# A hybrid attention block on eight cores: gates, bias rows and masks a tick earlier in the per-tick queues, squares and late sums on other ticks

## Chip, cores and metric

One Trainium2 chip (trn2), all 8 NeuronCores. The program runs on every core without communication between them; the sequence is split, so that each core writes 256 of the 2048 output rows. The metric is the device time of the slowest core in microseconds (us), as the median over runs.

## The reference, cut to what is computed

One transformer layer in float32, sequence 2048, width 1024, and then a final RMSNorm:

```python
mod = silu(c) @ w_ada + b_ada                      # six vectors of 1024
h = rms_norm(x, g_norm_mix) * (1 + scale_a) + shift_a
proj = h @ w_in                                    # qa ka va | qb kb vb f_logit
log_f = log_sigmoid(f_logit + b_forget)
ya = swa_sink_attention(qa, ka, va)                # group A: 8 heads, window of 2 chunks of 64
yb = forgetting_attention(qb, kb, vb, log_f)       # group B: 8 heads, causal,
                                                   # logit[t,s] = q.k/8 + F[t] - F[s], F = cumsum(log_f)
x = x + gate_a * (concat(rms_norm(ya), rms_norm(yb)) @ w_out)
h = rms_norm(x, g_norm_ffn) * (1 + scale_f) + shift_f
x = x + gate_f * (swiglu(h @ w_gate_up) @ w_down)
out = rms_norm(x, g_final)
```

Group B needs keys, values and forget gates of all 2048 rows. Every core computes them for itself; only its queries are its own 256 rows.

## The kernel before, in words

**Number format.** Each float32 operand of a large product is split into a high part (rounded to the fp32r format) and a low part (the rest). A product is three matmuls: high by high, high by low, low by high (`split_product`, lines 85 to 87). So each weight panel and each half group of x is made three times: raw, high part by ScalarE (L1056 for panels, "hl" for x), low part by GpSimd (L732 for panels, L763 for x).

**Stages.** `stage_mix` computes the modulation, the projections and both attentions. After it come the output projection, the feed-forward part and the final norm; the diff does not touch their instructions. The mix stage takes the first 400 us or so of the span.

**Ticks.** Class `Plan` lays the mix stage out in numbered ticks. A tick holds one dense job on TensorE, which is one bank of PSUM of projection work, and around it the pieces of the attention. The first 5 ticks are jobs of the opening. Then come four groups of 512 keys and values, 16 jobs each, which begin at the ticks `base` = 5, 21, 37 and 53: four v jobs, four k jobs, four v, four k. Job n stands in tick n. What else belongs to a tick is an item in `extra` (work) or `loads` (DMAs):

- "sq" and "rs": ScalarE squares a tile of 128 tokens (L1037, `square`) with a row sum, and after four such tiles takes the root of their mean (L1044 to 1050, `root`). "nw" is a Newton step on VectorE (L1278). "rt" on TensorE turns four columns of the result into rows by transposes (L819, `rows_of_rstd`). "st" loads a token tile (L611, `load_st`), which waits for the square of the tile that held the buffer before; there are three buffers.
- "G": TensorE sums the logarithms of the forget gates, VectorE copies the sums to SBUF, "nf" writes them to DRAM (L698, four DMAs), and "bias" reads two of those rows back, spread over the 128 partitions (L648, `load_bias`), 512 KB each, into one of three buffers. A unit of attention adds its bias to the scores.
- "mask" loads the causal mask of a group. "mk": GpSimd adds it to a bias (L774, two operations), for those units whose keys may lie ahead of the queries.
- "w": high and low part of a weight panel (two operations of 128x512 or 128x528 on GpSimd). "raw" loads the panel (L623).
- "t1", "h32", "hl": one half of a group of x on its way: GpSimd multiplies by the root (L755), ScalarE applies the modulation (L1170), ScalarE copies the high part, GpSimd subtracts it (L763). Half n = 9 is the last; its second half of tiles is i = 1.
- "lp", "late_in", "L": three of the six modulation vectors are worked out here. VectorE adds 24 tiles of w_ada, each times its column of silu(c), to the sum `late_sum` (L1565, 128x1024 each, numbered 0 to 23, eight to a vector). They use the same three token buffers. After each eight "L" takes column sums on TensorE (L792).

**Units.** The attention is 32 units: 8 of group A, numbers 0 to 7, then 8, 8, 4 and 4 of the four groups of B. A unit goes through fixed ticks after its start: scores on TensorE (L937), add of the bias with a minimum on VectorE (L1373), exponential on ScalarE, transposes (L954), split, product with v_b (L974), a sum of the parts on VectorE into out_t (L1406, "R"), and a combine on TensorE (L983, "C"). The units of groups 0 and 1 start every second tick from `base` + 8; those of groups 2 and 3 start at `base` + 9, 11, 15 and 17.

**What sets the order.** `plan.items` is one list over all ticks. Each engine walks it and issues its own part in order; semaphores do the rest. So the place of an item in the list is its place in the queue of its engine. SyncE issues the loads in this order too, each with its own wait, and a load that has to wait holds up all those behind it. Within a tick the order is: evictions of the job before ("ev"), R, Y, G, L, rt, then transposes, scores, the job, products, combine, splits, logits, exponentials, then `extra`, then `loads`:

```python
out += extra[k] + loads[k]
```

An eviction of a job is a high part by ScalarE (L1191 for a k or v job) and then a low part by VectorE (L1538 for a v job).

## Time and profile before

| what | value |
|---|---|
| median of 3 runs | 662.22 us (651.55 to 664.84) |
| the profiled execution, device time | 654.64 us |
| its span, first to last instruction of the slowest core (core 0) | 652.9 us |
| spans of cores 0 to 7 | 652.9, 647.2, 651.1, 642.6, 650.7, 640.4, 644.8, 651.7 us |
| TensorE busy (PE) | 588.8 us, 90% |
| VectorE busy (DVE) | 408.5 us, 63% |
| ScalarE busy (ACT) | 326.0 us, 50% |
| GpSimd busy (POOL) | 242.9 us, 37% |
| moved by DMA | 124.79 MB, 191 GB/s in the mean |

The profile is one execution, recorded by the hardware on the slowest core; busy time is that of the instructions themselves, so what is left of the span is idle time. PE is TensorE's matmuls, PEld its weight loads, SP is SyncE. PEclk is the granted clock of TensorE as a share of the full 2.4 GHz: 1.00 is 2.4, 0.50 is 1.2 GHz. A row of the timeline begins with the start and the busy time of some equal instructions in a row; at its end stands in brackets how long the engine was idle ahead of it, and whose instruction it had waited for. "xN" is the number of instructions.

### The profile page before, as it was taken

To read this page: it belongs to the slowest core of one execution; us is meant where nothing else is said; L and a number is where in the kernel's file an instruction comes from. 1 tells how busy PE (TensorE), PEld (TensorE's weight loads), DVE (VectorE), ACT (ScalarE), POOL (GpSimd) and SP (SyncE) were. 2 spreads that over 40 slices of the span, in tenths; PEclk is the share of its full clock that TensorE was granted. 3 is DMA by queue.
4 is the path that set the end of the run, shared out by engine and by line. 5 is a ranking of instruction groups with operands and counts; after the bars stand their busy time and mean duration, and the time that the engine had idled before them with its cause. 6 is when DMAs were issued, how large, how long until landed. Compare 5 with 4: busy or idle time off the path is not lost. (4 is left out here: it accounts for less than half of the span.)

```text
span 652.9 us, 10138 instructions; the slowest of 8 cores (640.4 to 652.9 us)
## 1 busy us (share of the span) xinstructions
PE 588.8 (90%) x3717; PEld 531.8 (81%) x3717; DVE 408.5 (63%) x841; ACT 326.0 (50%) x610; POOL 242.9 (37%) x173
## 2 busy tenths in 40 slices
PE   3398978987999999999979999598999999999995
PEld 2398877877898889988878898487899999987884
DVE  1796597753589499576856346755646666554435
ACT  3135667776675566456444334546544443354301
POOL 1264440474797757857274445208000000000000
PEclk9685898998899999899998999899999999999998
DMA  7999648466777777715352352097745766568101
GB/s 223 337 316 321 186 162 260 146 168 222 242 207 258 232 274 211 226 66 180 98 194 97 103 198 106 0 292 226 256 158 179 244 226 193 164 231 338 41 2 64
DMA packets 46695, 124.79 MB, mean 191 GB/s; under 512 B 3710, under 2 KB 23606, under 8 KB 45494
## 3 DMA queue, kind: packets, MB, share of 16 engines
q1 hardware_dynamic: 46646, 124.15, 58.1%
q8 instruction: 30, 0.49, 0.3%
q14 instruction: 19, 0.16, 0.1%
HBM read 123.02 MB, written 1.11 MB: 190 GB/s over the span
## 5 line engine op out<-in xcount | busy, mean ns | idle before, releaser
L732 POOL TENSOR_TENSOR w_lo<-w_raw,w_hi 128x512 fp32r<-128x512 f32 (+1 forms) x64 | 87.8, 1399 | 117.5 <-ACT w_hi L1056 117.5
L1959 DVE TENSOR_TENSOR o_lo<-o_raw,o_hi 128x3072 fp32r<-128x3072 f32 (+2 forms) x22 | 67.4, 3064 | 34.1 <-ACT o_hi L1861 34.1
L85 PE MATMUL o_bank<-o_hi,in_t_hi 128*128 128x384 f32 (+1 forms) x256 | 84.5, 330 | 3.7 <-DVE in_t_lo L2004 3.0
L87 PE MATMUL o_bank<-o_hi,in_t_lo 128*128 128x384 f32 (+1 forms) x256 | 82.4, 322 | 0.0
L86 PE MATMUL o_bank<-o_lo,in_t_hi 128*128 128x384 f32 (+1 forms) x256 | 82.3, 322 | 0.0
L85 PE MATMUL p_acc<-w_hi,h_halves 128*128 128x264 f32 (+1 forms) x256 | 77.7, 304 | 2.7 <-DVE v_b L1538 2.7
L1861 ACT ACTIVATE o_hi<-o_raw 128x3072 fp32r<-128x3072 f32 (+2 forms) x24 | 61.3, 2557 | 29.2 <-PE o_bank L87 24.7
L87 PE MATMUL p_acc<-w_hi,h_halves 128*128 128x264 f32 (+1 forms) x256 | 74.7, 292 | 0.0
L86 PE MATMUL p_acc<-w_lo,h_halves 128*128 128x264 f32 (+1 forms) x256 | 74.5, 291 | 0.0
L85 PE MATMUL p_acc<-h_halves,w_hi 128*128 128x512 f32 (+1 forms) x184 | 66.2, 360 | 0.3 <-DVE y L1427 0.3
L86 PE MATMUL p_acc<-h_halves,w_hi 128*128 128x512 f32 (+1 forms) x184 | 62.9, 342 | 0.0
L87 PE MATMUL p_acc<-h_halves,w_lo 128*128 128x512 f32 (+1 forms) x184 | 62.7, 341 | 0.0
L1373 DVE CUSTOM_DVE_ANT_0 prob<-p_sc,bias 128x512 f32<-128x512 f32 (+1 forms) x64 | 37.3, 620 | 36.2 <-POOL bias L774 28.6
L85 PEld LDWEIGHTS p_acc<-w_hi,h_halves 128*128 128x128 f32 x256 | 50.6, 198 | 9.1 <-issue 4.0
L1198 ACT ACTIVATE pt<-p_tp 128x512 fp32r<-128x512 f32 x56 | 33.5, 597 | 48.9 <-PE p_tp L954 48.9
L85 PEld LDWEIGHTS o_bank<-o_hi,in_t_hi 128*128 128x128 f32 x256 | 48.3, 189 | 4.8 <-issue 3.7
L86 PEld LDWEIGHTS p_acc<-w_lo,h_halves 128*128 128x128 f32 x256 | 50.6, 198 | 0.0
L87 PEld LDWEIGHTS p_acc<-w_hi,h_halves 128*128 128x128 f32 x256 | 50.5, 197 | 0.0
L86 PEld LDWEIGHTS o_bank<-o_lo,in_t_hi 128*128 128x128 f32 x256 | 48.4, 189 | 0.0
L87 PEld LDWEIGHTS o_bank<-o_hi,in_t_lo 128*128 128x128 f32 x256 | 48.3, 189 | 0.0
L1209 ACT ACTIVATE prob<-prob,at_max_neg 128x512 f32<-128x512 f32 (+1 forms) x64 | 42.1, 661 | 12.3 <-DVE at_max_neg L1393 9.3
L1543 DVE TENSOR_TENSOR pt<-p_tp,pt 128x512 fp32r<-128x512 f32 x56 | 38.4, 686 | 11.5 <-ACT pt L1198 11.3
(240 smaller groups left out, 1428.1 us busy)
## 6 DMA issues: line engine op xcount, KB each, us to landing
o_raw<-in_w_gate_up SPq DMA_DIRECT2D x12, 1536.0 KB, 9.0
w_raw<-in_w_pan SPq DMA_DIRECT2D x24, 512.0 KB, 4.5
bias<-nf_rows SPq DMA_DIRECT2D x24, 512.0 KB, 7.1
tokens<-in_w_ada SPq DMA_DIRECT2D x24, 512.0 KB, 6.4
o_raw<-in_w_down SPq DMA_DIRECT2D x7, 1536.0 KB, 7.9
ada<-in_w_ada_mix SPq DMA_DIRECT2D x16, 512.0 KB, 14.4
tokens<-in_x_tok SPq DMA_DIRECT2D x15, 512.0 KB, 8.8
x_half<-in_x_half SPq DMA_DIRECT2D x7, 1024.0 KB, 8.5
```

Source lines behind the costliest of these rows:

```text
L85: nc.tensor.matmul(out, a_hi, b_hi, start=first, stop=False)
L86: nc.tensor.matmul(out, a_hi, b_lo, start=False, stop=False)
L87: return nc.tensor.matmul(out, a_lo, b_hi, start=False, stop=last)
L732: last = nc.gpsimd.tensor_tensor(w_lo[:, slot, rows, 0:w], raw_part(n)[:, rows, :], f32(w_hi[:, slot, rows, 0:w]), ALU.subtract)
L1198: nc.scalar.activation(pt[q % 2][:, :, 0, :], tp[q % 2][:, :].rearrange("p (j q) -> p j q", q=P), ACT.Copy)\
L1209: nc.scalar.activation(prob[u % 2][:, hd, 0:w], prob[u % 2][:, hd, 0:w], ACT.Exp, bias=m_neg[:, u, hd:hd + 1], scale=-1.0, accum_out=dn[:, ...
L1373: last = nc.vector.tensor_tensor_reduce(out=prob[u % 2][:, hd, 0:w], in0=sc[hd][:, 0:w], in1=bias[u % 3][:, hd, 0:w], scale=1.0, scalar=-4 ...
L1543: nc.vector.tensor_sub(pt[q % 2][:, :, 1, :], tp[q % 2][:, :].rearrange("p (j q) -> p j q", q=P), f32(pt[q % 2][:, :, 0, :])).then_inc(E[" ...
L1861: nc.scalar.activation(hi, whole, ACT.Copy).then_inc(w_hi_ready, 1)
L1959: nc.vector.tensor_sub(lo, whole, f32(hi)).then_inc(w_lo, 1)
```

## The change

The program computes the same. Line numbers of the changed file differ by up to 10; those given here are of the file before, but for rows of the changed kernel's order. What is edited:

- Squares of groups 3 and 4 (eight token tiles, one in a tick) start at `base[0]` + 4 and + 9 in place of + 3 and + 7, so that they no longer overlap; their transposes into rows ("rt") move from + 9 and + 12 to + 11 and + 16.
- Gates, forget rows and biases: "G", "nf" and the first "bias" loads of each group stand at `base` + 5 in place of + 6. In SyncE's loads of that tick the forget rows come first, then biases and mask, then what else there is (panels, token tiles, x, w_ada tiles).
- The mask has its own buffer in place of a part of `late_sum`'s, so that the mask of group 0 is loaded at tick 2, without a wait for the products of group A.
- "mk" stands two ticks ahead of its unit for all but the first pair of heads, and first among the items of its tick, so ahead of the panels' low parts on GpSimd.
- Late sums: the first eight start at `base[0]` + 16 (before + 14), the next at `base[1]` + 9 (+ 7), the last at `base[2]` + 2 (+ 10). The load of the gate biases is issued at `base[2]` + 3 (before `base[3]`), with a wait for an earlier half of x.
- The low part of half 9, i = 1 is made by VectorE in one operation of 128x1024 in place of two of 128x512 on GpSimd.
- The statistics of y share the tiles of the statistics of x.

```diff
-        for g, first in {2: base[0] - 1, 3: base[0] + 3, 4: base[0] + 7}.items():
+        for g, first in {2: base[0] - 1, 3: base[0] + 4, 4: base[0] + 9}.items():
...
-        self.rt_at = {1: 1, base[0] + 4: 2, base[0] + 9: 3, base[0] + 12: 4}
-
-        self.gates_at = {base[g] + 6: g for g in range(NG)}
+        self.rt_at = {1: 1, base[0] + 4: 2, base[0] + 11: 3, base[0] + 16: 4}
+
+        self.gates_at = {base[g] + 5: g for g in range(NG)}
...
-            loads[base[g] + 6].append(("nf", g))
-            loads[base[g] + 6 + 2 * (g == 0)].append(("mask", g))
+            loads[base[g] + 5 if g else 2].append(("mask", g))
...
-                extra[at[u] - 1].append(("mk", u))
+                extra[at[u] - (2 if p else 1)].insert(0, ("mk", u))
...
-        loads[base[0] + 12].append(("late0", 0))
-        loads[base[3]].append(("gate_bias", 0))
-        for v, first in enumerate((base[0] + 14, base[1] + 7, base[2] + 10)):
+        loads[base[0] + 14].append(("late0", 0))
+        loads[base[2] + 3].append(("gate_bias", 0))
+        for v, first in enumerate((base[0] + 16, base[1] + 9, base[2] + 2)):
...
-                when = max(when, base[g] + 6)
+                when = max(when, base[g] + 5)
             loads[when].append(("bias", u))
+        for g in range(NG):
+            first = [item for item in loads[base[g] + 5] if item[0] in ("bias", "mask")]
+            loads[base[g] + 5] = [("nf", g)] + first + [item for item in loads[base[g] + 5] if item not in first]
...
-    mask = at("mask", [P, GROUP], offset=a_at + D * 4)
+    mask = at("mask", [P, GROUP])
...
-                    else:
-                        sp.wait_ge(E["p_done"], plan.first_piece[8])
...
-                    sp.wait_ge(E["h_lo_slow"], 2 * (plan.NH - plan.FAST))
+                    sp.wait_ge(E["h_lo_slow"], 2 * slow_index(plan.NH - 2) + 2)
...
+                    if (n, i) == (plan.NH - 1, 1):
+                        continue
...
+                elif item == ("hl", plan.NH - 1, 1):
+                    n = plan.NH - 1
+                    hh, hl, w = h_parts(n)
+                    rows = slice(DT // 2, DT)
+                    dve.wait_ge(E["h_hi_slow"], 2 * slow_index(n) + 2)
+                    nc.vector.tensor_sub(hl[:, rows, :], xs[n % 2][:, rows, :], f32(hh[:, rows, :])).then_inc(E["h_lo_slow"], 1)
```

**SyncE around the forget rows of group 0.** In the kernel before, `nf_rows<-forget_bias` are the four writes, bias2, bias0 and bias1 behind them those of units 8, 9 and 10; w_raw1 and w_raw2 are panels 6 and 7, and the first tokens1 is token tile 11:

```order
L611 DMA tokens0_61<-in_x_tok 128x1024
L611 DMA tokens1_62<-in_x_tok 128x1024
L623 DMA w_raw1_101<-in_w_pan 128x1024
L623 DMA w_raw2_102<-in_w_pan 128x1024
L611 DMA tokens2_63<-in_x_tok 128x1024
L611 DMA tokens0_61<-in_x_tok 128x1024
L698 DMA nf_rows<-forget_bias_111 8x128 x4
L648 DMA bias2_75<-nf_rows 128x1024
L648 DMA bias0_73<-nf_rows 128x1024
L648 DMA bias1_74<-nf_rows 128x1024
L623 DMA w_raw0_100<-in_w_v01 128x1056
```

In the changed kernel, the same place:

```order
L613 DMA tokens0_61<-in_x_tok 128x1024
L700 DMA nf_rows<-forget_bias_111 8x128 x4
L650 DMA bias2_75<-nf_rows 128x1024
L650 DMA bias0_73<-nf_rows 128x1024
L650 DMA bias1_74<-nf_rows 128x1024
L625 DMA w_raw1_101<-in_w_pan 128x1024
L625 DMA w_raw2_102<-in_w_pan 128x1024
L613 DMA tokens1_62<-in_x_tok 128x1024
L613 DMA tokens2_63<-in_x_tok 128x1024
L625 DMA w_raw0_100<-in_w_v01 128x1056
L613 DMA tokens0_61<-in_x_tok 128x1024
```

In the first piece the rows of tokens are tiles 10, 11, 12 and 13, in the second 10 ahead of the forget rows and 11, 12 and 13 behind them. So the forget rows and the three biases now go out ahead of panels 6 and 7 and of token tile 11.

**GpSimd around the mask of unit 26**, which is in bias2, the row `bias2_75<-bias2_75,mask_108` behind those of units 24 (bias0) and 25 (bias1); in the kernel before:

```order
L774 TENSOR_TENSOR bias0_73<-bias0_73,mask_108 128x512 x2
L774 TENSOR_TENSOR bias1_74<-bias1_74,mask_108 128x512 x2
L732 TENSOR_TENSOR w_lo_99<-w_raw0_100,w_hi_98 128x4x128 x2
L732 TENSOR_TENSOR w_lo_99<-w_raw1_101,w_hi_98 128x528 x2
L732 TENSOR_TENSOR w_lo_99<-w_raw2_102,w_hi_98 128x528 x2
L774 TENSOR_TENSOR bias2_75<-bias2_75,mask_108 128x512 x2
L763 TENSOR_TENSOR h_halves_68<-x_half1_58,h_halves_68 128x512 x2
```

In the changed kernel:

```order
L776 TENSOR_TENSOR bias0_73<-bias0_73,mask_108 128x512 x2
L732 TENSOR_TENSOR w_lo_99<-w_raw2_102,w_hi_98 128x4x128 x2
L776 TENSOR_TENSOR bias1_74<-bias1_74,mask_108 128x512 x2
L732 TENSOR_TENSOR w_lo_99<-w_raw0_100,w_hi_98 128x4x128 x2
L776 TENSOR_TENSOR bias2_75<-bias2_75,mask_108 128x512 x2
L732 TENSOR_TENSOR w_lo_99<-w_raw1_101,w_hi_98 128x528 x2
L732 TENSOR_TENSOR w_lo_99<-w_raw2_102,w_hi_98 128x528 x2
L776 TENSOR_TENSOR bias0_73<-bias0_73,mask_108 128x512 x2
```

The mask of unit 26 stood behind three panels' low parts and stands now between the first of them and the other two; that of unit 24 (the first pair of the group) keeps its tick.

## Rows read from the trace of the kernel before

**Rows 1.** The list of cores.

```profile
core 0: 652.9 us, clock 0.947
core 1: 647.2 us, clock 0.943
```

**Rows 2.** The page, part 2: granted clock of TensorE in 40 slices, in tenths.

```profile
PEclk9685898998899999899998999899999999999998
```

**Rows 3.** Timeline of TensorE: start us, us, engine line, operation, [idle before <-releaser].

```profile
142.07 0.55 PE L983 MATMUL p_acc<-halves,out_t 128*128 128x64 f32 x4
...
145.80 0.39 PE L85 MATMUL p_acc<-w_hi,h_halves 128*128 128x256 f32 x1 [2.73 <-DVE v_b L1538]
...
162.28 1.08 PE L819 MATMUL p_acc<-ident,stat_rstd 128*128 128x128 f32 x4 [3.67 <-DVE stat_rstd L1278]
...
217.16 1.84 PE L792 MATMUL p_acc<-ones,late_sum 128*128 128x1 f32 x16
...
342.41 1.11 PE L983 MATMUL p_acc<-halves,out_t 128*128 128x64 f32 x4 [3.83 <-DVE out_t L1406]
```

**Rows 4.** Windows: us, busy us (x) of PE PEld DVE ACT POOL, PEclk, DMA share, GB/s.

```profile
123.98:128.15 4.17, 4.17 (x27) 3.58 (x26) 2.17 (x7) 4.17 (x12) 4.17 (x5) 1.00 0.29 98
147.30:150.70 3.40, 3.40 (x18) 3.22 (x16) 0.00 (x0) 1.71 (x3) 1.58 (x2) 0.50 1.01 356
161.00:167.80 6.80, 5.53 (x19) 4.09 (x20) 4.21 (x13) 3.94 (x9) 1.93 (x2) 0.50 0.88 216
224.40:260.10 35.70, 34.35 (x258) 31.14 (x257) 31.00 (x64) 22.73 (x51) 24.08 (x16) 1.00 0.78 245
274.70:310.50 35.80, 35.80 (x250) 31.68 (x249) 23.93 (x67) 19.39 (x42) 24.06 (x20) 1.00 0.33 114
341.90:348.70 6.80, 6.29 (x27) 5.21 (x28) 3.58 (x9) 4.08 (x10) 6.29 (x5) 0.50 0.01 2
```

**Rows 5.** Timeline of VectorE.

```profile
154.65 0.42 DVE L1538 TENSOR_TENSOR v_b<-p_acc,v_b 128x256 fp32r<-128x256 f32 x1 [7.35 <-ACT v_b L1191]
...
337.88 0.69 DVE L1373 CUSTOM_DVE_ANT_0 prob<-p_sc,bias 128x512 f32<-128x512 f32 x1 [5.92 <-POOL bias L774]
```

**Rows 6.** Timeline of ScalarE.

```profile
134.10 1.04 ACT L1037 ACTIVATE tokens<-tokens 128x1024 f32<-128x1024 f32 x1
...
136.09 1.08 ACT L1170 ACTIVATE x_half<-x_half,mod,a_mix 128x256 f32<-128x256 f32 x2
...
153.20 1.06 ACT L1037 ACTIVATE tokens<-tokens 128x1024 f32<-128x1024 f32 x1 [4.16 <-DMA tokens<-in_x_tok]
```

**Rows 7.** Timeline of GpSimd.

```profile
329.02 6.25 POOL L732 TENSOR_TENSOR w_lo<-w_raw,w_hi 128x528 fp32r<-128x528 f32 x4 [2.99 <-ACT w_hi L1056]
```

**Rows 8.** Timeline of SyncE, whose rows are the issues of DMAs.

```profile
130.82 1.37 SPq L698 DMA_DIRECT2D nf_rows<-forget_bias  x4
...
137.83 1.28 SPq L648 DMA_DIRECT2D bias<-nf_rows  x3
...
141.01 2.19 SPq L611 DMA_DIRECT2D tokens<-in_x_tok  x2
...
212.83 1.33 SPq L698 DMA_DIRECT2D nf_rows<-forget_bias  x4
```

**Rows 9.** Instructions of line 1565: duration ns min/median/max, first and last start us.

```profile
L1565 DVE SCALAR_TENSOR_TENSOR late_sum<-tokens,c_act,late_sum x21: 1273/1730/2370, 181.3 to 353.3; 128x1024 f32<-128x1024 f32 x21
```

**Rows 10.** Landings: biases issued from 137.83, tiles from 141.01, group 1's biases from 219.8.

```profile
DMA to landing us min/median/max: 6.2/10.0/11.9
...
DMA to landing us min/median/max: 12.2/12.3/12.5
...
DMA to landing us min/median/max: 7.0/9.4/11.7
```

**Rows 11.** Core 1: timeline of TensorE, then a window (columns as in Rows 4).

```profile
156.02 0.62 PE L819 MATMUL p_acc<-ident,stat_rstd 128*128 128x128 f32 x4 [2.21 <-DVE stat_rstd L1278]
...
156.90:160.30 3.40, 3.40 (x12) 2.19 (x11) 2.48 (x6) 2.52 (x4) 1.50 (x2) 0.50 0.90 353
```

2 lines of the change are left out of this document (1 added, 1 removed).

## The prediction

> **What bounds the kernel now.** I read the list of cores first: the run ends with the slowest of eight, core 0 at 652.9 us, with core 1 at 647.2 [rows 1]. The page gives TensorE 588.8 us of 652.9, so what can be won is its idle time and the time at half clock. The granted-clock row shows where that is: dips in the opening, then one near slice 9, one in slice 10, one in slice 16 and one in slice 21 [rows 2]. The timeline of TensorE names the waits ahead of them [rows 3]: 2.73 us before job 14 for VectorE's v_b, 3.67 us before the transposes of the statistics, 3.83 us before the combine of unit 25 for out_t. The windows put the clock at 0.50 (1.2 of 2.4 GHz) for 3.4, 6.8 and 6.8 us behind these three [rows 4], each time after a stretch with TensorE idle.
>
> Then I followed each wait through the other engines. VectorE stood 7.35 us for ScalarE's v_b and, later, 5.92 us for a masked bias of GpSimd [rows 5]. ScalarE's delay was a 4.16 us wait for a token tile [rows 6]. GpSimd masked unit 26's bias only behind four low parts of panels, which ran from 329.02 for 6.25 us [rows 7]. SyncE's queue is the last link: the forget rows go out at 130.82, but the first bias that reads them only at 137.83 [rows 8].
>
> **The change, term by term**, in core 0's times.
>
> (a) Masks ahead of panels. The mask of unit 26 now stands ahead of these four, where GpSimd sat idle for 2.99 us [rows 7]; its two operations take 3.1 at the same row's pace (6.25 for four), so it ends near 329, and VectorE comes to it at 337.88 - 5.92 = 332.0. VectorE's wait goes and with it TensorE's 3.83 us [rows 3, 5]. The 6.8 us at half clock behind it cost 3.4 [rows 4]. Together -7.2 us. Little takes its place: the late sums have left this stretch, and the low half of x that VectorE takes over stands behind the sum of unit 25. I price that subtraction at 1.3 us, as the one late-sum step that VectorE does alone (1.273 at least, [rows 9]); it waits for ScalarE's high part but nothing on TensorE waits for VectorE at that moment. Without this cover it costs 0 to 3 us.
>
> (b) Gates, bias rows and mask of group 0 a tick earlier. A tick here is 4.17 us [rows 4]. The forget rows leave near 126.7 instead of 130.8, where the DMA engines are busy for 0.29 of the time [rows 4], and the biases follow near 129.1, not 137.8: four issues take 1.37 [rows 8], and I estimate 1 us for the landing with little in front. The statistics' fourth transposes move from tick 17 to tick 21. So the waits of 2.73 and 3.67 us in their old form go, with half of 3.4 and 6.8 us of clock: -11.5 us.
>
> (c) What this moves. SyncE has one queue, and the biases now stand ahead of panels 6 and 7 and of token tile 11, which before went out before them. ScalarE squares tile 11 in tick 12, and comes to it at 136.3 (the square of 134.10, which is one of an earlier tile then, the x part, 1.08, and no root between them, [rows 6]). Six such loads (three biases, a panel, two token tiles) took from 137.83 until 12.5 us behind the issue at 142.3, so 17.0 us, to land [rows 8, 10]. From 129.1 that makes 146.1. The lower end goes by the 356 GB/s of a stretch with the queue full [rows 4]: 3.15 MB in 8.8 us, so some 139.4 with the first load's start. Square and root of a group take 136.09 - 134.10 = 2.0 us on ScalarE [rows 6], the high part of k_b 0.7, the low part and the sum of unit 7 on VectorE 0.7 each (as operations of this size do, [rows 5]). Only then can combine 7 run on TensorE, which stands at 142.07 now [rows 3]: 4.1 us behind the landing, a wait of 1.5 to 8.2 us. I take 6.0, nearer to the same six loads than to the best rate. A wait of 3.67 us was followed by 6.8 us at half clock, so 3.4 more, and ScalarE then has one square more per tick in ticks 14 to 17: 1.0. Term: +10.4 us (range 1.5 to 12.6).
>
> The Trainium skill, DMA: Bandwidth & Descriptors, section "Queues, rings and completion order", says that completion is not in order for one issuing engine, since a later transfer on fewer DMA engines can finish before an earlier one. The longest landings here are those issued last (6.2 to 11.9 for the three biases, 12.2 and 12.5 for the tiles behind them, [rows 10]), so for these 512 KB tiles the order holds. By its "HBM-per-NC limit" of about 358 GB/s tile 11 would land as at the lower end, an estimate of 1.5 us for the wait in place of 6.0 and a sum 4.5 us lower; the rows with a full queue at 356 GB/s agree with that figure as a peak, and the 17.0 us say that this place does not reach it.
>
> (d) The same in group 1. The forget rows of group 1 leave about 4.2 us before 212.83 [rows 8], at 208.6, and the biases 3 us later; behind them stand two panels and a 1 MB x half before the w_ada tile of late-sum step 7: with the mask in front 3.9 MB. The third bias of group 1 landed 11.7 us behind its issue with five loads (2.6 MB) under way [rows 10], so 3.9 MB take 17.5 us at that pace and 11 at 356 GB/s: the tile lands between 222.6 and 229.1. Its column sums stand two ticks behind 217.16 [rows 3] now, near 226, and need the tile, a late-sum step of 1.3 to 2.4 us [rows 9] and an eviction of 0.7. That is a wait of 0 to 6.2 us; I take 3.5, and 2.5 for the clock. What goes is 1.3 us of small waits in that stretch: TensorE is busy 34.35 of 35.70 us [rows 4]. Term: +4.7 us (range -1.3 to +8.3).
>
> (e) Late sums 16 to 23 move from ticks 47 to 54 into 39 to 46. There VectorE is busy 23.93 of 35.80 us [rows 4]. Eight steps at 1.27 us bring 34.1, which fits; at 2.2, 41.5, which does not. The stretch with the same eight steps in group 1 stood at 31.00 of 35.70 and cost TensorE 1.35 us [rows 4]. GpSimd is busy 24.06 us of that stretch, so both kinds will occur: at the median 1.73 [rows 9] it is 37.8 of 35.8. I take 2.0 us of waits and 0.5 of clock: +2.5 us. The upper end: eight steps at 2.37 and 2.6 us for a tile that is late behind group 2's biases make 45.5 of 35.8, so 9.7, and 3.4 of clock: 13.1 (range 0 to 13.1).
>
> The Trainium skill, SBUF — State Buffer, section "Who interferes with whom", says that a VectorE instruction with two SBUF inputs and a GpSimd one that reads SBUF exclude each other, the second waiting until the first has finished. The spread from 1.273 to 2.370 us for one form agrees. By it, with GpSimd busy 24.06 of 35.80 us, VectorE has no room in ticks 39 to 46, and term (e) goes towards 13.1 in place of 2.5: that is rival B, which rests on the rows alone. The same rule speaks against giving VectorE the low part of x, where GpSimd makes one at the same time.
>
> **Sum.** 652.9 - 7.2 - 11.5 + 10.4 + 4.7 + 2.5 = 651.8, and the 1.7 us that lie around the span (654.64 less 652.9) make 653.5; I say 653. Core 1 lost less before: 2.21 us where core 0 has 3.67, half of 3.4 us of clock, nothing before job 14 [rows 11], in all 3.9. With the same new terms it comes to 647.2 - 3.9 - 7.2 + 10.4 + 4.7 + 2.5 = 653.7, so the cores draw together and no core is far below the slowest. The profiled execution, 654.64, is 1.1% below the median of the three runs, 662.22, and near their lowest, 651.55; so the forecast may read up to 1.2% higher in a median taken like that one.
>
> **Rivals.** A: the new queue order costs nothing. Tile 11 and w_ada tile 7 land in time because the gates' earlier rows find an empty queue, and (c) to (e) vanish. Then core 0 ends at 634 and core 1 decides: 647.2 - 3.9 - 7.2 = 636.1, so 638 us. For it: the DMA engines are 0.29 busy in the tick from 123.98 [rows 4]; against: the 17.0 us, and the 4.16 us for which ScalarE waited for just such a tile [rows 6]. B: slower. VectorE becomes the bound in ticks 39 to 46, since most late steps meet GpSimd there, while (c) and (d) stand at their upper ends: 652.9 - 18.7 + 12.6 + 8.3 + 13.1 = 668.2, so 670 us. It decides once VectorE's work in that stretch exceeds some 38 us. For it: 23.93 us are taken before the steps come; against: the stretch in group 1 cost 1.35 us. C: the change does not do what it says at 338: the mask is early, but the combine of unit 25 then waits for the next thing on VectorE, the subtraction behind ScalarE's high part, as long as before. Then (a) gives nothing: 653.5 + 7.2, 661 us. Against it: the sum of unit 25 stands ahead of the subtraction.
>
> **How the numbers follow.** Forecast 0.52, A 0.22, B 0.15, C 0.11. A measurement of this kernel can tell about 2% from no change, that is 641.5 and 667.7. Faster takes A but for its upper edge, and the low edge of the forecast: 0.25. Slower takes most of B and an edge of C: 0.13. The rest, 0.62, is within. The forecast's own range, with (c) from 5 to 12, (d) from 0 to 9 and (e) from 0 to 6, is 641 to 661; the range given reaches over most of A and half of B, 637 to 665.
>
> **What would show it.** Right: no wait before the combine of unit 25; ScalarE waiting 4 to 10 us for a token tile near 137 and TensorE some 6 us before combine 7; TensorE waiting near 226 for the late sum, and VectorE for a tokens DMA; core spans within 5 us of one another. Wrong: ScalarE without a DMA wait in ticks 11 to 14 (rival A), or a stretch near 275 to 310 in which VectorE is busy over 95% and TensorE waits often (rival B).

## The result, and the profile after

The changed kernel took 662.93 us, the median of 4 runs (660.59 to 665.41); the kernel before took 651.55, 652.98, 662.22 and 664.84 us in the four runs beside it. Some runs of either kernel are slow ones, over 1.5% above the fastest of the same kernel or with a lower granted clock on part of the cores, and every ratio here compares fast runs alone, in this case 662.93 with 652.27 us, the median of the first two. The ratio is 1.0164, 95% interval 1.0098 to 1.023: the change made the kernel slower by 1.6%. In the later comparisons the kernel before stood at 652.3 to 652.8 us, so the 662.22 us of the first table was 1.5% too high as a base. In what follows 0.001 of a ratio is 0.65 us.

The profiled execution of the changed kernel took 660.59 us, its span 658.8 us, on core 1. The list of cores, two lines of eight:

```profile
core 0: 643.3 us, clock 0.947
core 1: 658.8 us, clock 0.946
```

Core 0, the slowest before [rows 1], is 9.6 us shorter than it was (3.8 us of this were there already at the combine of unit 0, at 103.80 in place of 107.58); core 1 is 11.6 us longer. So the comparison to make is core 1 with core 1; core 0 has the same waits in smaller form (2.56 us before combine 7, 0.62 before the column sums). The cores fall into two sets: 1, 3, 4 and 7 span 654.9 to 658.8 us, with 5.96 to 7.21 us of wait before combine 7 and 4.26 to 5.67 before the column sums; 0, 2, 5 and 6 span 640.1 to 649.9, with 2.44 to 4.31 and 0.62 to 3.04. The granted clock of core 1 in 40 slices:

```profile
PEclk9685998998999979989999999889999999999999
```

The row in [rows 2] is that of core 0. On core 1 the stretches at half clock between 110 and 390 us were, before the change, 3.4 us near 157, 3.4 near 256 and 6.8 near 334. Now the dips, counted from 0, stand in slices 9, 14 and 17. Ahead of each the timeline of TensorE on core 1 has a wait (the last brackets: us idle, and for whom):

```profile
120.16 0.50 PE L85 MATMUL p_acc<-h_halves,w_hi 128*128 128x512 f32 x1 [0.85 <-DVE rstd_rows L1287]
...
148.45 1.12 PE L985 MATMUL p_acc<-halves,out_t 128*128 128x64 f32 x4 [6.04 <-DVE out_t L1408]
...
229.80 3.54 PE L794 MATMUL p_acc<-ones,late_sum 128*128 128x1 f32 x16 [5.46 <-DVE k_b L1546]
...
277.01 0.73 PE L976 MATMUL p_o<-pt,v_b 128*128 128x256 f32 x4 [1.63 <-DVE out_t L1408]
...
295.98 0.41 PE L992 MATMUL p_acc<-upto,forget 128*32 128x128 f32 x2 [0.60 <-DVE forget L1472]
...
322.00 0.74 PE L976 MATMUL p_o<-pt,v_b 128*128 128x256 f32 x4 [2.71 <-DVE out_t L1408]
```

These answer to [rows 3] and [rows 11]. The wait of before on the transposes of the statistics does not occur, nor does the one before the combine of unit 25. In their place stand 6.04 us before the combine of unit 7, 5.46 us before the column sums of the first late vector, and 1.63, 0.60 and 2.71 us in group 2. The windows that answer to [rows 4] (us; busy us of PE, PEld, DVE, ACT, POOL; PEclk, DMA share, GB/s):

```profile
147.00:153.80 6.80, 5.35 (x24) 5.33 (x25) 6.16 (x25) 5.43 (x12) 4.97 (x4) 0.50 0.56 188
228.90:239.10 10.20, 9.30 (x44) 9.33 (x45) 6.03 (x18) 3.08 (x8) 7.42 (x6) 0.50 0.73 241
280.10:283.50 3.40, 3.40 (x15) 2.35 (x14) 2.60 (x6) 0.60 (x1) 3.14 (x3) 0.50 0.95 355
276.00:312.00 36.00, 34.38 (x224) 29.68 (x225) 27.99 (x69) 16.32 (x38) 28.21 (x20) 0.95 0.65 215
```

6.8, 10.2 and 3.4 us passed at 0.50 of the clock (1.2 GHz), each behind one of the waits. In the last window, the 36 us of group 2, VectorE is busy for 27.99 us: it has room.

What did the two long waits wait for? First SyncE's queue around tick 10, core 1, which answers to [rows 8]:

```profile
129.20 1.61 SPq L650 DMA_DIRECT2D bias<-nf_rows  x3
130.86 3.03 SPq L625 DMA_DIRECT2D w_raw<-in_w_pan  x2
133.93 1.57 SPq L613 DMA_DIRECT2D tokens<-in_x_tok  x2
```

The biases leave at 129.20, the two panels at 130.86, token tile 11 at 133.93. ScalarE, which squares that tile, answers to [rows 6]:

```profile
144.50 1.06 ACT L1039 ACTIVATE tokens<-tokens 128x1024 f32<-128x1024 f32 x1 [8.93 <-DMA tokens<-in_x_tok]
```

It stood 8.93 us for the tile. From the issue of the first bias to the use of tile 11, the sixth load, it took from 129.20 to 144.50, 15.3 us, and TensorE began combine 7 at 148.45, another 4 us later. The pace is not one pace. These are windows of core 1, from 1.8 us behind that issue, and then the first six of these microseconds on core 0, whose first bias left at 125.59 (columns as above):

```profile
131.00:137.00 6.00, 6.00 (x31) 5.01 (x32) 3.42 (x13) 4.34 (x8) 6.00 (x6) 1.00 0.79 171
137.00:144.50 7.50, 5.41 (x41) 4.63 (x39) 0.00 (x0) 0.00 (x1) 2.89 (x3) 1.00 1.02 397
```

```profile
127.39:133.39 6.00, 5.80 (x30) 4.82 (x30) 3.91 (x14) 4.67 (x8) 6.00 (x6) 1.00 0.94 312
```

While the bias rows come in, core 1 moved 171 GB/s and core 0 312; behind them both moved about 400. The same six microseconds ran at 152 to 171 GB/s on cores 1, 3, 4 and 7, where tile 11 was used 15.2 to 16.4 us behind the first bias, and at 251 to 317 on the other four, where that took 12.2 to 13.5. So the cores that decide the time are those whose bias rows came in slowly. Why they did on these four, no run shows. Then VectorE:

```profile
227.17 1.82 DVE L1573 SCALAR_TENSOR_TENSOR late_sum<-tokens,c_act,late_sum 128x1024 f32<-128x1024 f32 x1 [7.93 <-DMA tokens<-in_w_ada]
...
228.91 0.74 DVE L1546 TENSOR_TENSOR k_b<-p_acc,k_b 128x256 fp32r<-128x256 f32 x2
...
313.38 2.15 DVE L1573 SCALAR_TENSOR_TENSOR late_sum<-tokens,c_act,late_sum 128x1024 f32<-128x1024 f32 x1 [4.53 <-DMA tokens<-in_w_ada]
...
345.84 0.69 DVE L1375 CUSTOM_DVE_ANT_0 prob<-p_sc,bias 128x512 f32<-128x512 f32 x1 [0.25 <-PE p_sc L939]
```

VectorE stood 7.93 us for w_ada tile 7, the last of 3.9 MB issued in that tick, and 4.53 us for tile 21 behind the biases of group 2. It keeps its order, so the low part of k_b at 228.91 came late, and with it TensorE's next bank. The last row is the score of unit 26, the place of the 5.92 us of before [rows 5]: it waits 0.25 us, for the scores themselves. GpSimd had masked that bias in time (this answers to [rows 7]):

```profile
339.31 2.53 POOL L776 TENSOR_TENSOR bias<-bias,mask 128x512 f32<-128x512 f32 x2
342.74 5.18 POOL L732 TENSOR_TENSOR w_lo<-w_raw,w_hi 128x528 fp32r<-128x528 f32 x4 [0.90 <-ACT w_hi L1058]
```

### The profile page after: what moved, and what is told of

It reads as the page before. It is cut to its first block and busy times, and to the rows that moved or that the text cites. A ratio compares the mean times of both kernels' runs of the same rounds, so it can differ in the third digit from the quotient of the medians.

```text
span 658.8 us, 10137 instructions; the slowest of 8 cores (640.1 to 658.8 us)
## 1 busy us (share of the span) xinstructions
PE 589.7 (90%) x3717; PEld 533.9 (81%) x3717; DVE 411.9 (63%) x842; ACT 325.8 (49%) x610; POOL 242.1 (37%) x171
## 5 line engine op out<-in xcount | busy, mean ns | idle before, releaser
L85 PEld LDWEIGHTS p_acc<-w_hi,h_halves 128*128 128x128 f32 x256 | 51.4, 201 | 5.8 <-issue 4.3
L87 PEld LDWEIGHTS p_acc<-w_hi,h_halves 128*128 128x128 f32 x256 | 51.3, 200 | 0.0
L1211 ACT ACTIVATE prob<-prob,at_max_neg 128x512 f32<-128x512 f32 (+1 forms) x64 | 42.0, 661 | 10.4 <-DVE at_max_neg L1395 9.1
L738 POOL TENSOR_TENSOR w_lo<-w_raw,w_hi 128x512 fp32r<-128x512 f32 x18 | 28.1, 1584 | 43.3 <-ACT w_hi L1066 43.3
## 6 DMA issues: line engine op xcount, KB each, us to landing
ada<-in_w_ada_mix SPq DMA_DIRECT2D x16, 512.0 KB, 12.9
```

The costliest lines, as they stand in the source:

```text
L85: nc.tensor.matmul(out, a_hi, b_hi, start=first, stop=False)
L87: return nc.tensor.matmul(out, a_lo, b_hi, start=False, stop=last)
L738: nc.gpsimd.tensor_tensor(lo, open_raw(m).rearrange("p (t c) -> p t c", c=P), f32(hi), ALU.subtract)\
L1211: nc.scalar.activation(prob[u % 2][:, hd, 0:w], prob[u % 2][:, hd, 0:w], ACT.Exp, bias=m_neg[:, u, hd:hd + 1], scale=-1.0, accum_out=dn[:, ...
```

## The experiments

Six kernels start from the changed kernel, two from the kernel before, three from e7_heads_sums_old, which is one of the first six, and one from e11. "After" is the changed kernel; all ratios are to the kernel before.

| run | starts from | what is edited | ratio, 95% interval |
|---|---|---|---|
| the change | before | all | 1.0164 (1.0098 to 1.023) |
| e1_tile11_first | after | token tile 11 ahead of group 0's forget rows | 1.0026 (0.9996 to 1.0055) |
| e2_wada_first | after | w_ada tiles 7 and 21 ahead of the forget rows | 0.9971 (0.9934 to 1.0008) |
| e3_heads | after | both of these | 0.9886 (0.9857 to 0.9915) |
| e9_tile11_before_panels | after | tile 11 behind the biases, ahead of the panels | 1.0102 (1.0041 to 1.0163) |
| e4_sums_old | after | late sums at their ticks of before | 0.9971 (0.9928 to 1.0014) |
| e7_heads_sums_old | after | late sums at old ticks; tiles 11 and 9 ahead | 0.9848 (0.9821 to 0.9874) |
| e5_masks_only | before | masks ahead of panels | 1.0051 (1.0023 to 1.0078) |
| e10_masks_low_dve | before | masks ahead, VectorE makes the last low part | 0.9929 (0.9901 to 0.9957) |
| e8_low_gpsimd | e7 | GpSimd makes the last low part again | 0.9942 (0.9921 to 0.9963) |
| e11_masks_groups_2_3 | e7 | early masks in groups 2 and 3 alone | 1.0023 (0.9981 to 1.0065) |
| e12_x_first | e11 | x half 8 ahead as well | 0.9967 (0.9932 to 1.0001) |
| e13_best | e7 | x half 8 ahead as well | 0.9835 (0.9809 to 0.9861) |

**Is it the order of SyncE's queue?** The first run moves one load ahead of the forget rows, in tick 10; the second moves one in tick 26 and one in tick 42. The edit of the first, with `[("late_in", 7), ("late_in", 21)]` in place of the list for the second:

```diff
+            head = [item for item in [("st", 11)] if item in loads[base[g] + 5]]
             first = [item for item in loads[base[g] + 5] if item[0] in ("bias", "mask")]
-            loads[base[g] + 5] = [("nf", g)] + first + [item for item in loads[base[g] + 5] if item not in first]
+            loads[base[g] + 5] = head + [("nf", g)] + first + [item for item in loads[base[g] + 5] if item not in first + head]
```

> The changed kernel with one load moved: in SyncE's loads of tick 10 token tile 11 goes out ahead of the forget rows, biases and panels of group 0. Queue theory: tile 11 was late only because 2.6 MB stood ahead of it; ScalarE's wait of 8.9 us for it goes, with it TensorE's wait of 6.0 us before combine 7 and the 3.4 us that the 6.8 us at half clock cost. The waits near 224 (5.5 us) and 319 (2.7 us) stay. Core 1 some 649, the time about 9 us under the changed kernel's 662.9, so near 654, ratio to before about 0.995 to 1.00. Rival, bandwidth theory: the same bytes have to come in the same stretch, so the panel, a bias or tile 12 becomes late in its place; the gain is under 3 us and a DMA wait of over 4 us stays in ScalarE's or VectorE's rows between 130 and 165.

Measured 1.0026, just above the 0.995 to 1.00, and 9.0 us less than the changed kernel, as expected. TensorE's timeline on core 1, the slowest, has no wait between 131 and 214 us, and no time at half clock there. Something did become late in the tile's place, ScalarE's panel:

```profile
140.66 1.06 ACT L1059 ACTIVATE w_hi<-w_raw 128x1024 fp32r<-128x1024 f32 x1 [3.01 <-DMA w_raw<-in_w_pan]
```

but these 3.01 us cost TensorE nothing. The wait before the column sums stayed, at 5.90 us. On core 3 a wait of 3.01 us for out_t stands ahead of 180.57; the last section comes back to it.

> The changed kernel with two loads moved: w_ada tile 7 ahead of the forget rows in tick 26, w_ada tile 21 ahead of those in tick 42. Queue theory: VectorE's DMA waits of 7.9 us near 219 and 4.5 us near 309 go, with them TensorE's 5.5 us ahead of the column sums, 2.7 us near 319 and the half-clock time behind the first (10.2 us, cost 5.1): 13 us less than the changed kernel, about 650, ratio to before 0.985 to 0.995; the 6.0 us before combine 7 stay. Rival, VectorE theory: VectorE has too much work in ticks 37 to 46 whichever tile comes when, so waits of 1.6, 0.6 and 2.7 us stay and the gain is only the first, 10.6 us at most and 5.5 if the clock still falls.

Measured 0.9971, 12.6 us less than the changed kernel; 13 had been expected. The wait before the column sums is gone, the 2.71 us near 319 have become 0.60. The waits of 1.63 and 0.57 us in group 2 stayed, with 6.8 us at half clock behind the first, so that part of the VectorE theory holds. And combine 7 is as late as without this edit (core 5, the slowest):

```profile
146.77 1.12 PE L986 MATMUL p_acc<-halves,out_t 128*128 128x64 f32 x4 [7.06 <-DVE out_t L1409]
```

> The changed kernel with the three loads moved at once: token tile 11 ahead of the forget rows of group 0, w_ada tile 7 ahead of those of group 1, w_ada tile 21 ahead of those of group 2. Queue theory: the gains of the two single runs add up (1.0164 to 1.0026 and 1.0164 to 0.9971 of before), so 1.0164 - 0.0138 - 0.0193 = 0.983 of before, about 642 us; no wait of TensorE over 2 us between 120 and 400. Rival: the loads compete for the same stretch and the waits only move, ratio 0.993 or more.

Measured 0.9886: together the two moves are worth 0.0278 where their sum would be 0.0331. The two gains nearly add; the rival's 0.993 is outside the interval, and so is the 0.983. The expectation of no wait over 2 us was wrong too: on the slowest core, 2, TensorE waits 2.74 us for out_t near 178, with 6.8 us at half clock behind it, and on core 5 3.35 us. On these two cores (641.7 and 640.5 us) VectorE's first late-sum step lasted 6.92 and 7.14 us; on the other six, which span 637.6 us or less, it lasted 1.42 or 1.43. The last section shows the row. The 4.1 us between core 2 and the slowest of the six are as much as is missing, 0.0053 or 3.5 us.

**Is it the bytes ahead, or the issue?** Here tile 11 stays behind the biases, and only the two panels (1 MB) go behind it:

```diff
-            loads[base[g] + 5] = [("nf", g)] + first + [item for item in loads[base[g] + 5] if item not in first]
+            rest = [item for item in loads[base[g] + 5] if item not in first]
+            tile = [item for item in rest if item == ("st", 11)]
+            loads[base[g] + 5] = [("nf", g)] + first + tile + [item for item in rest if item not in tile]
```

> The changed kernel with token tile 11 behind the forget rows and the three biases of group 0, but ahead of panels 6 and 7. Before it stood behind both. In core 1 of the changed kernel tile 11 landed 15.3 us behind the issue of the first bias (129.2 to 144.5) as one of six loads, and TensorE began combine 7 another 4 us later. If loads are served mostly in the order of issue, so that the bytes ahead count, tile 11 lands some 10 us behind the first bias (four loads at the pace of six), near 139.4, and the wait of TensorE falls from 6.0 to about 1 us; time about 8 us less than the changed kernel, ratio 1.004. If all loads under way share the rate, the panels issued a microsecond behind it slow it as before: landing near 143 or later, a wait of 4 us or more, ratio 1.012 or more.

Neither number: 1.0102. SyncE and ScalarE on the slowest core, 6:

```profile
128.20 1.61 SPq L652 DMA_DIRECT2D bias<-nf_rows  x3
129.87 1.38 SPq L615 DMA_DIRECT2D tokens<-in_x_tok  x1
```

```profile
141.14 1.06 ACT L1041 ACTIVATE tokens<-tokens 128x1024 f32<-128x1024 f32 x1 [6.10 <-DMA tokens<-in_x_tok]
```

```profile
145.09 0.66 PE L987 MATMUL p_acc<-halves,out_t 128*128 128x64 f32 x4 [3.23 <-DVE out_t L1410]
```

The tile was issued 1.7 us behind the first bias and used 12.9 us behind it, where core 1 of the changed kernel took 15.3. Core by core that time is 10.2 to 13.6 us here and 12.2 to 16.4 there, 2.2 less in the mean: the 1 MB put behind the tile saved 2.2 us of the 5.1 that four loads at the pace of six would give. From issue to use it took 11.3 us, in the changed kernel 10.6. Two things are behind this. The pace is lowest while the bias rows come in (162 GB/s from 130 to 136 on core 6, 337 from there to the tile), and they stayed ahead of it. And later loads share the rate: at 262 GB/s core 1 of the changed kernel had moved 4.0 MB when it used the sixth load, and the six make 3.1. How the 2.9 us divide between the two is open. TensorE's wait is 3.23 us here, 3.1 to 4.4 on cores 1, 3, 5, 6 and 7 and 0.5 to 1.6 on the others, between the two forecasts on the cores that decide.

**Are the late sums too dense in group 2?**

```diff
-        loads[base[0] + 14].append(("late0", 0))
+        loads[base[0] + 12].append(("late0", 0))
-        for v, first in enumerate((base[0] + 16, base[1] + 9, base[2] + 2)):
+        for v, first in enumerate((base[0] + 14, base[1] + 7, base[2] + 10)):
```

> The changed kernel with the three late sums at their ticks of before (first steps at base[0] + 14, base[1] + 7, base[2] + 10, first loads at base[0] + 12). If the crowding of VectorE in ticks 39 to 46 is what costs, the waits of 1.6, 0.6 and 2.7 us near 275, 295 and 319 go, with 1.7 us of clock, in all 6.6. The column sums then no longer hang on the w_ada tile that is loaded behind the forget rows of group 1; queue theory: VectorE, in order, still waits some 5 us for a later tile at about tick 27 to 28, since one w_ada tile still stands behind 3.9 MB, so TensorE still waits 3 to 5 us within two ticks of it, total about 654. Rival: no wait there at all, then 10.6 us more go, total about 646.

Measured 0.9971, that is 12.6 us less than the changed kernel, between the 9 and the 17 that the two forecasts of 654 and 646 make. The waits near 275 and 319 are gone, the 0.6 us before the gates of group 2 are not, so these come from elsewhere. Nothing stands before the column sums. The w_ada tile of tick 26 is now tile 9, and VectorE waited 1.57 us for it, until 224.84. TensorE's next wait ends 14 us later (core 1):

```profile
238.97 0.74 PE L976 MATMUL p_o<-pt,v_b 128*128 128x256 f32 x4 [2.56 <-DVE out_t L1408]
```

It hangs on another thing, a masked bias, for which VectorE waited 2.64 us:

```profile
230.76 2.53 POOL L776 TENSOR_TENSOR bias<-bias,mask 128x512 f32<-128x512 f32 x2
```

```profile
233.42 0.69 DVE L1375 CUSTOM_DVE_ANT_0 prob<-p_sc,bias 128x512 f32<-128x512 f32 x1 [2.64 <-issue]
```

GpSimd was busy with a half of x for 6.98 us up to 230.79. So the late tile itself no longer reached TensorE, as the rival said, and the expected wait of 3 to 5 us for it did not come.

The next one has the late sums at their old ticks and the loads ahead (tile 11, and tile 9 in place of 7):

> The changed kernel with late sums at their ticks of before and with token tile 11 and the one w_ada tile of tick 26 (tile 9 in this order) ahead of the forget rows. If the crowding of VectorE by late sums in ticks 37 to 46 still costs (waits of 1.6, 0.6 and 0.6 us and 3.4 of clock stayed when tiles 7 and 21 came in time), this one is 3 to 5 us faster than the kernel that only moves the three loads: ratio 0.977. Rival: the late sums at their old ticks meet the bias rows and the low part of x near 236 and 333 (waits of 2.6 and 0.3 us) and the two are equal within 0.3%.

Measured 0.9848. That is 0.0038 or 2.5 us better than the run with moved loads alone, with intervals that overlap a little: the size is below the 3 to 5 us, and the 0.977 is missed. Even the sign shows little: the kernel with moved loads had the long first late-sum step on its slowest core, and this one has it on none (1.93 us at most). So whether the density of late sums costs anything once the tiles come in time is not shown.

**What are the early masks worth?** The kernel before with this one line:

```diff
-                extra[at[u] - 1].append(("mk", u))
+                extra[at[u] - (2 if p else 1)].insert(0, ("mk", u))
```

> The kernel before with one edit: the masking of biases stands two ticks ahead of its unit for all but the first pair of heads, and first in its tick. Theory: the wait of 3.8 us before the combine of unit 25 and the 3.4 us of half clock behind it go, on every core: 7.2 us less than before, ratio 0.989. Rival (my case C): the combine then waits for something else of VectorE as long as before, ratio 1.00. In group 0 the mask of group 0 still waits for its load behind the forget rows, so the waits between 143 and 162 stay as they are.

Measured 1.0051: slower, against my expectation. The wait of 3.8 us is gone from its place, and a larger one stands further on, 4.4 us on each of cores 0 to 4 and 7 (core 1 here; "issue" says that the profile shows no releaser):

```profile
351.77 0.36 PE L85 MATMUL p_acc<-w_hi,h_halves 128*128 128x264 f32 x1 [4.37 <-issue]
```

GpSimd in the same core shows what it waited for:

```profile
338.76 4.49 POOL L774 TENSOR_TENSOR bias<-bias,mask 128x512 f32<-128x512 f32 x2
343.21 2.55 POOL L763 TENSOR_TENSOR h_halves<-x_half,h_halves 128x512 fp32r<-128x512 f32 x2
345.71 3.52 POOL L732 TENSOR_TENSOR w_lo<-w_raw,w_hi 128x512 fp32r<-128x512 f32 x2
349.19 2.48 POOL L763 TENSOR_TENSOR h_halves<-x_half,h_halves 128x512 fp32r<-128x512 f32 x2
```

The masks of units 26 and 27 now run at 338.76, ahead of the low parts of the last half of x. Its second part ends at 349.19 + 2.48 = 351.67, and TensorE goes on at 351.77. The mask had only changed places with what TensorE needs next. By itself this swap loses nothing: 4.37 us and 3.4 at half clock stand in place of 3.84 and 6.8. What makes the kernel slower stands earlier. On core 1 (656.0 us, 647.2 before) the wait before the transposes of the statistics is 5.38 us, before the change 2.21; near 192 there is a new one of 1.33, near 232 one of 2.33 in place of 1.09 [rows 11]; and 6.8, 6.8 and 3.4 us at half clock replace 3.4 and 3.4. The wait near 190 is on all of these cores, the longer one near 230 on four of the six, the growth before the transposes on some only. What they come from is open.

> The kernel before with masks ahead and with the last low part of x made by VectorE, nothing else. Theory: the masks alone moved the wait of 3.8 us near 335 to one of 4.4 us near 347 for the low part of x on GpSimd; with VectorE making it both are gone: 5 to 7 us less than with masks alone, ratio to before 0.994 to 0.998 (masks alone: 1.0051; the small waits near 156, 190 and 231 that the masks brought in groups 0 and 1 stay). Rival: VectorE, which has late sums in these ticks, hands the low part over as late as GpSimd did, ratio 1.003 or more.

Measured 0.9929: with the low part on VectorE as well, the kernel gains 0.0122 or 8 us over the masks alone, a little more than the 5 to 7 expected, and 4.6 over the kernel before. VectorE and GpSimd in core 7, each with one part:

```profile
337.17 1.30 DVE L1499 TENSOR_TENSOR h_halves<-x_half,h_halves 128x1024 fp32r<-128x1024 f32 x1 [1.25 <-ACT h_halves L1180]
```

```profile
337.35 4.52 POOL L765 TENSOR_TENSOR h_halves<-x_half,h_halves 128x512 fp32r<-128x512 f32 x2
```

VectorE made its 128x1024 in 1.30 us; I had priced it at 1.3. GpSimd's two operations beside it and beside a late-sum step of 2.31 us took 4.52 us, where two take 2.5 in the run above. The opposite edit, in the kernel with moved loads and old late sums:

> As the kernel with moved loads and old late sums, but GpSimd makes the last low part of x again. Theory from the run with masks alone: the masks of units 26 and 27 stand ahead of this low part on GpSimd, it ends some 4 to 5 us later, and TensorE waits 4.4 us for it before the last k job of group 2, with 3.4 us at half clock: 5 to 6 us slower than with VectorE (0.008 to 0.009 in the ratio), on every core. Rival: the wait of 4.4 us came from the late sums or from something else in that kernel, and the low part on GpSimd costs under 1 us here.

Measured 0.9942 against 0.9848: 6.1 us slower, and the wait is back with its size.

```profile
340.22 0.56 PE L85 MATMUL p_acc<-w_hi,h_halves 128*128 128x264 f32 x1 [4.36 <-issue]
```

So the early masks and the low part on VectorE are one edit: the first without the second loses, with it wins.

**Should the early masks stay in groups 0 and 1?** The kernel with moved loads and old late sums still waits 1.3 to 2.7 us for GpSimd near 172 to 182. I took this for the same displacement.

```diff
-                extra[at[u] - (2 if p else 1)].insert(0, ("mk", u))
+                extra[at[u] - (2 if p else 1)].insert(0, ("mk", u)) if g >= 2 else extra[at[u] - 1].append(("mk", u))
```

> As the kernel with moved loads and old late sums (ratio 0.9848), but masks stand two ticks ahead only in groups 2 and 3; in groups 0 and 1 they have their place of before, one tick ahead and last. Theory: the waits of 1.3 to 2.7 us near 172 to 182 come from low parts of x and panels that stand behind an early mask on GpSimd, as the 4.4 us did in the run with masks alone; they go, with half of 3.4 us of clock: 3 to 4 us less, ratio 0.979. Rival: without the early masks VectorE waits for a bias of GpSimd in these groups again, as near 158 before, and the ratio is 0.985 to 0.99.

Measured 1.0023, 11.4 us slower than 0.9848: my theory fell, and the rival was too mild. GpSimd, VectorE and TensorE on the slowest core, 7:

```profile
162.12 5.04 POOL L756 TENSOR_TENSOR x_half<-x_half,rstd_rows 128x512 f32<-128x512 f32 x4 [3.02 <-DMA x_half<-in_x_half]
167.12 2.54 POOL L777 TENSOR_TENSOR bias<-bias,mask 128x512 f32<-128x512 f32 x2
169.62 5.07 POOL L733 TENSOR_TENSOR w_lo<-w_raw,w_hi 128x528 fp32r<-128x528 f32 x4
174.65 2.47 POOL L766 TENSOR_TENSOR h_halves<-x_half,h_halves 128x512 fp32r<-128x512 f32 x2
```

```profile
169.78 0.69 DVE L1376 CUSTOM_DVE_ANT_0 prob<-p_sc,bias 128x512 f32<-128x512 f32 x1 [5.46 <-issue]
...
171.01 6.66 DVE L1571 TENSOR_SCALAR late_sum<-tokens,c_act 128x1024 f32<-128x1024 f32 x1
```

```profile
178.66 1.22 PE L977 MATMUL p_o<-pt,v_b 128*128 128x256 f32 x4 [9.32 <-DVE out_t L1409]
```

The mask of unit 11, at 167.12, stands behind the multiplication of a half of x at 162.12, which takes 5.04 us. VectorE waits 5.46 us for that bias. Its next operation, the first tile of a late sum, lasts 6.66 us; then TensorE has waited 9.32 us for out_t. On the other seven cores this first step lasts 1.71 to 1.77 us and the same wait of TensorE is 3.8 us at most, so core 7 is not the case to explain. Core 1 is 12.2 us longer than in the kernel without this edit. Of these only 1.2 are there at the first column sums (211.28 in place of 210.05); at the second ones it is 9.7 (263.62 in place of 253.94). GpSimd and SyncE on core 1 in between:

```profile
210.45 2.51 POOL L777 TENSOR_TENSOR bias<-bias,mask 128x512 f32<-128x512 f32 x2
```

```profile
202.93 1.67 SPq L701 DMA_DIRECT2D nf_rows<-forget_bias  x4
212.98 0.36 SPq L706 DMA_DIRECT2D mask<-in_masks  x1
```

The load of group 1's mask waits for the last mask operation of group 0 (`sp.wait_ge(E["masked"], 4 * g)`), and everything behind it in SyncE's queue waits too: biases and panels leave 9 us later than in the kernel without this edit (213.44 in place of 204.51). GpSimd then waits 11.05 us for the high part of a panel, and TensorE 3.40 and 3.66 us near 225 and 240. So the early masks are needed in group 0 mostly because they release the loads of group 1; what stands ahead of the first column sums, GpSimd's long operations among it, made 1.2 us on this core. A kernel in which only the wait of that load is another was not run.

> As the run with early masks in groups 2 and 3 alone, and x half 8 (1 MB) ahead of the forget rows of group 1 in tick 26. Theory: near 219 GpSimd waits for this half, which lands some 14 us behind the biases, and the mask of unit 17 stands behind it, so VectorE waits 4.7 us for that bias and TensorE 2 to 4 us; with the half in time this wait goes: 2 to 4 us less than that run, ratio 0.974 to 0.977. Rival: the forget rows and biases come 3 us later behind 1 MB, so units 16 and 17 wait for their bias instead and nothing is gained.

> As the kernel with moved loads and old late sums (ratio 0.9848, early masks in all groups), with x half 8 ahead of the forget rows of group 1 as well. Between the two runs with early masks in groups 2 and 3 alone, this move was worth 0.0056. If it works the same way here, where GpSimd waits near 219 for this half and VectorE waits 4.7 us near 228 for the bias behind it, the ratio is 0.978 to 0.982. Rival: that gain came from the order of masks in those runs, and here the biases behind 1 MB more come late: 0.985 or more.

The edit of both adds `("x", 8)` to the loads ahead in tick 26. What it aims at is VectorE's wait on core 3 of the kernel with moved loads and old late sums:

```profile
228.16 0.69 DVE L1376 CUSTOM_DVE_ANT_0 prob<-p_sc,bias 128x512 f32<-128x512 f32 x1 [4.67 <-POOL bias L777]
```

Between the two kernels without early masks in groups 0 and 1 it was worth 0.0056 (0.9967 against 1.0023), with intervals that overlap; but on core 1 the half landed at 204.0 in place of 230.0, and the waits of TensorE near 225 and 238, which it was meant to remove, were 3.2 and 4.1 us as against 3.4 and 3.7. So the gain has another source, and my reason for it was wrong: in both kernels the mask load held the queue, and GpSimd waited 11.05 and 10.81 us for a panel before it came to that half. Between the two with all masks early it was 0.0013 (0.9835 against 0.9848), within the intervals, and a wait of 3.68 us stayed near 231 on the slowest core, 2. ScalarE, GpSimd and VectorE there:

```profile
216.93 1.06 ACT L1059 ACTIVATE w_hi<-w_raw 128x1024 fp32r<-128x1024 f32 x1 [2.32 <-DMA w_raw<-in_w_pan]
```

```profile
218.07 3.12 POOL L733 TENSOR_TENSOR w_lo<-w_raw,w_hi 128x512 fp32r<-128x512 f32 x2 [7.33 <-ACT w_hi L1059]
```

```profile
229.79 0.69 DVE L1376 CUSTOM_DVE_ANT_0 prob<-p_sc,bias 128x512 f32<-128x512 f32 x1 [5.47 <-POOL bias L777]
```

With the half of x in time, GpSimd waits in its place for the high part of a panel, which had been issued at 205.11 behind two biases; then come the low part, 6.00 us for the half of x, and only then the mask. So it is again a load displaced by bias rows. A kernel with that panel ahead was not run. Either of these two, at 0.984 to 0.985, beats both the kernel before and the changed one: 642.09 us against 652.82 in the same comparison.

## Why the prediction was wrong

The forecast of 653.0 us stood 1.4% below the 662.22 us then at hand and 0.3% below the profiled execution, so it said no change or slightly faster. It came out slower, 662.93 us: inside the range of 637 to 665, but 1.6% above the kernel before. The steps that failed are (d) and (e), both too small, and the base. The added terms were in core 0's times, and there the sum failed the other way: 651.8 us forecast, 643.3 measured, since (c) and (d) came out at 2.56 and 0.62 us of wait, and 3.8 us were won ahead of the combine of unit 0, where no term stands. So the cores did not draw together, as the sum had it: the spans lie within 18.7 us and not within 5. Step by step, on core 1, for which the prediction had 653.7:

- **(a) masks**, -7.2 us. The 3.84 us and the half clock behind them are gone from core 1, as forecast, and the whole change shows nothing in their place. But the reasoning missed what the edit depends on: with the masks alone, GpSimd's low part of x is late by 4.4 us, which takes back nearly all of the term, and that kernel was 0.5% slower. I treated the low part as a small cost of VectorE, while it is what makes the term come true. In the kernel before, both edits together brought 4.6 us and not 7.2; new waits of 1.3 us near 190 and 2.3 near 230 go against it.
- **(b) gates earlier**, -3.9 on core 1. Its waits and its clock are gone. There was a new 0.85 us near 120 and 0.20 near 131, which I had not seen. It was not run alone.
- **(c) token tile 11**, +10.4. Right in place, cause and size on this core: ScalarE waited 8.93 us, TensorE 6.04 (6.0 forecast), 6.8 us at half clock behind it. Moving the tile gave back 9.0 us. On the other seven cores the wait was 2.44 to 7.21 us, so that the size agrees so well is in part luck. By the Trainium skill, DMA: Bandwidth & Descriptors, section "Specifications", with its HBM-per-NC limit of about 358 GB/s, the wait would have been an estimated 1.5 us. Between 129.2 and 144.5 the core moved 262 GB/s, and in the second half of that 397, above the figure (400 in the row of core 1 before, below): the prediction took 358 for a peak, which these rows do not bear out, and the measurement decides.
- **(d) w_ada tile 7**, +4.7. Right in place and cause on core 1, and too small: this is one step that failed. The tile was used from 227.17, in the stretch of 222.6 to 229.1 that I had given, but I took the middle, 3.5 us of wait, where 5.46 came. The 10.2 us at half clock cost 5.1, where I took 2.5. Against this go what the stretch had before, 1.09 and 0.28 us of waits and 3.4 us at half clock, shown below. So +7.5 by the profile.
- **(e) late sums in group 2**, +2.5. The other, and the larger miss. Measured 1.63, 0.60 and 2.71 us and 3.4 at half clock, +6.6. The price was that of a full VectorE. It was busy 27.99 of 36.0 us, and the largest wait was the late tile 21, again a load behind bias rows; I had put that in the upper end only.

The two rows of core 1 before on which (d) rests, TensorE's timeline and a window (columns as in the windows above):

```profile
225.09 0.74 PE L974 MATMUL p_o<-pt,v_b 128*128 128x256 f32 x4 [1.09 <-DVE out_t L1406]
```

```profile
255.90:259.30 3.40, 3.40 (x15) 2.66 (x16) 2.46 (x8) 3.38 (x4) 1.76 (x2) 0.50 1.02 400
```

The sum by the measured terms on core 1: 647.2 - 7.2 - 3.9 + 9.4 (6.04 and half of 6.8) + 7.5 + 6.6 + 0.8 (the two small waits, less 0.25 of before) - 0.5 (a small wait near 347 that went) = 659.9, and the span is 658.8. So no large cause is missing on that core. TensorE comes to the first transposes of y, near the end of the mix stage, 12.1 us later than before (402.21 in place of 390.06), so the whole loss lies ahead of them.

The base: I noted that 654.64 lay near the lowest of three runs and left it open which of the two is the kernel's usual time. It is 652.3 to 652.8 us, so the 653.0 forecast no change at all.

Rival A, that the new order costs nothing, is refuted by three waits of DMAs. Rival B had the right side and, in its half about (c) and (d), the right mechanism; its decisive point, VectorE over 38 us in group 2, was not reached. Rival C was wrong for the changed kernel; for the masks without the low part it had the effect right, that the wait only moves, and the reason wrong: GpSimd's next work, not VectorE's.

## What to carry to other kernels

When an early result is put at the head of an in-order DMA queue, price what it displaces, not the result: here 1.5 MB of rows of which the first was used 20 us later (149.27 on core 1) went ahead of one 512 KB tile that was needed within 10, and moving this tile and two of w_ada ahead turned 1.6% slower into 1.1% faster. An instruction moved ahead on an engine changes places with the next one that somebody waits for, so a reordering and the relief of that engine have to be tried together. Loads that wait for the moved instruction move with it, and hold up the queue behind them (the mask of group 1). When a bound is asymmetric (a landing between "just in time" and "6 us late"), and a stall also costs clock, the middle is too kind.

## What the hardware showed that I had not expected

One VectorE operation (`late_sum<-tokens,c_act`, 128x1024, one input, no sum) took 6.66 us where it takes 0.75 at the median of its kernel. It began at 171.01, while GpSimd ran six operations back to back from 169.62 to 177.12, and ended at 177.67, 0.55 us behind the last of them: it seems to have got no turn between them. It is not the only case. Core 2 of the kernel with three moved loads, where GpSimd ran without a gap until 179.79:

```profile
173.42 6.92 DVE L1571 TENSOR_SCALAR late_sum<-tokens,c_act 128x1024 f32<-128x1024 f32 x1
```

Among the first of these steps on the eight cores of all fourteen kernels, five were held like this: 4.35 us (core 6 of the kernel before), 7.16 (core 3 with tile 11 moved), 6.92 and 7.14 (cores 2 and 5 with three loads moved) and 6.66. The other 107 took 0.76 to 1.93 us, many beside the same row of GpSimd operations, as on core 1 of the kernel with early masks in groups 2 and 3 alone: 1.71 us at 170.69, in a row of GpSimd from 169.28 on. So it is rare, it is in the kernel before too, and twice it fell on the slowest core, which sets the time. The Trainium skill, SBUF — State Buffer, section "Who interferes with whom", says that a VectorE instruction with one SBUF input contends with GpSimd in a 2-port mode, which a `tensor_scalar` can enter, and that the one that comes second is blocked until the other has finished. The rows agree that VectorE was held, and show it held over more than one instruction, since one of these lasts 1.27 us. In the changed kernel the 21 two-input steps of the late sums (L1573, core 1) took 1.27 to 1.28 us in the seven cases with no GpSimd work beside them, and 1.34 to 2.35 us in the fourteen with some. That this is the mechanism was not tested by itself, and what decides between the 1.7 and the 7 us is open.
